# Projection and prompt mixing as one stage: block n projected in eight jobs on four PSUM banks, block n-1 mixed between the jobs

## The diff under test

One stage does both. Block n is projected in eight jobs on banks 0 to 3 (job 4 waits until job 0's bank is read, and so on, and job 0 of the next block for job 4). Between the jobs TensorE does the mixing of block n-1 in parts, on banks 4 to 7: scores after job 0, chunk mixing after job 2, its transposes after job 3, the softmax weights' transposes after jobs 4 and 5, the attention product after job 6. z without the gates stays in SBUF, in a ring of three blocks; only the gates of every block, and all of the sample's block, are stored. The scores' buffer and the transposed weights use the space of the weight pieces. The loops over blocks are unrolled, x of block 1 is loaded during the weight load, the sample's block is no longer given to the mixing of scores and chunks, and the barrier between the two stages is gone. ScalarE and VectorE take block 0's banks, as before, when they are through with all the weight pieces.

```diff
--- before.py
+++ after.py
-def project_stage(nc, a):
...
-def mix_prompt_stage(nc, a):
...
+def project_and_mix_stage(nc, a):
...
+    PIECE, SLOTS, RING = W_PIECE, 4, 3
...
+    JOBS = 8
...
+        piece = s.sb("piece", [P, SLOTS * KT * PIECE])
+        xt = s.sb("xt", [P, KT, P])
...
+        z, gates = s.sb("z", [P, RING, ZG]), s.sb("gates", [P, ZW - ZG])
...
+        yc, yt = s.sb("yc", [P, CW]), s.sb("yt", [P, 8, P])
...
+        parts = piece[:].rearrange("p (s k c) -> p s k c", s=SLOTS, k=KT)
+        sc = piece[:, 0:HEADS * 2 * P].rearrange("p (h t) -> p h t", h=HEADS)
+        prT = piece[:, HEADS * 2 * P:HEADS * 4 * P].rearrange("p (h t) -> p h t", t=P)
+        onehot = yc[0:BUCKETS, 0:TOEP]
+        early = yt[:].rearrange("p k t -> p (k t)")
+        rev, outside = early[0:HEADS, 0:TOEP], early[0:HEADS, 512:512 + TOEP]
...
+                    if j == 2 * SLOTS:
+                        load_x(1)
+                        sp.dma_start(gain[:], a.c_ln_g).then_inc(const_loaded, 16)
+                        sp.dma_start(shift[:], a.c_ln_b).then_inc(const_loaded, 16)
+                sp.wait_ge(bias_made, 1)
+                sp.dma_start(a.rev, rev.unsqueeze(1).broadcast_to([HEADS, P, TOEP])).then_inc(bias_stored, 16)
+                for dst, src in ((ident, a.c_ident), (ws, a.wsT), (tril, a.c_tril), (bs, a.bsT), (sink, a.sink_rows)):
+                    sp.dma_start(dst[:], src).then_inc(mix_loaded, 16)
+                sp.wait_ge(bias_stored, 16)
+                sp.dma_start(bias[:, :, P:2 * P], toeplitz(P)).then_inc(mix_loaded, 16)
+                for n in range(NB + 1):
+                    if n + 2 <= NB:
+                        load_x(n + 2)
+                    if n == 1:
+                        sp.wait_ge(biased, 1)
+                        sp.dma_start(bias[:, :, 0:P], toeplitz(0)).then_inc(left_loaded, 16)
+                    if n == NB - 1:
+                        sp.wait_ge(read[1], n + 1)
+                        sp.dma_start(a.k_prompt, z[:, n % RING, ZKV:ZKV + KVW]).then_inc(outs_stored, 16)
+                        sp.dma_start(a.v_prompt, z[:, n % RING, ZKV + KVW:ZU]).then_inc(outs_stored, 16)
+                    if n == NB:
+                        for job in range(3):
+                            sp.wait_ge(read[job], n + 1)
+                        sp.wait_ge(v_ready, n + 1)
+                        sp.dma_start(a.z[n + 1, :, 0:ZG], z[:, n % RING]).then_inc(outs_stored, 16)
+                    if mixed(n):
+                        sp.wait_ge(ycT_read, n)
+                        sp.wait_ge(ya_read, n)
+                        sp.dma_start(a.yT[:, :, (n - 1) * P:n * P], yt[:]).then_inc(y_stored, 16)
+                    sp.wait_ge(gates_ready, n + 1)
+                    sp.dma_start(a.z[n + 1, :, ZG:ZW], gates[:]).then_inc(gates_stored, 16)
+                sp.wait_ge(gates_stored, 16 * (NB + 1))
+                sp.wait_ge(y_stored, 16 * NB)
+                sp.wait_ge(outs_stored, 3 * 16)
...
+                def project(n, job):
+                    slot, r, bank = n % 2, rows_of(n), job % 4
+                    if job == 0:
+                        pe.wait_ge(x_ready, n + 1)
+                    if job >= 4:
+                        pe.wait_ge(read[job - 4], n + 1)
+                    elif n > 0:
+                        pe.wait_ge(read[job + 4], n)
+                    if n == 0:
+                        pe.wait_ge(w_ready, w_cols[job][1] // PIECE)
...
+                    mm.then_inc(full[job], 1)
+                def scores(n):
+                    pe.wait_ge(read[0], n + 1)
+                    pe.wait_ge(k_ready, n + 1)
+                    if n == 0:
+                        pe.wait_ge(zeroed, 1)
+                        pe.wait_ge(bias_made, 1)
+                    else:
+                        for q in range(4):
+                            pe.wait_ge(prT_read[q], n)
+                        pe.wait_ge(ya_read, n)
...
+                def gmlp(n):
+                    pe.wait_ge(biased, n + 1)
+                    pe.wait_ge(v_ready, n + 1)
+                    if n == 0:
+                        pe.wait_ge(ws_ready, 1)
...
+                def weights_columns(n, part):
+                    if part == 0:
+                        pe.wait_ge(normed, n + 1)
+                    else:
+                        pe.wait_ge(ycT_read, n + 1)
+                    for q in (2 * part, 2 * part + 1):
...
+                pe.wait_ge(bias_loaded, 48)
+                pe.matmul(ps[0:HEADS, 7, 0:TOEP], table[:], onehot, start=True, stop=True).then_inc(bias_full, 1)
+                for n in range(NB + 1):
+                    for job in range(JOBS):
+                        project(n, job)
+                        if mixed(n):
+                            if job == 0:
+                                scores(n - 1)
+                            elif job == 2:
+                                gmlp(n - 1)
+                            elif job == 3:
+                                gmlp_columns(n - 1)
+                            elif job == 4:
+                                weights_columns(n - 1, 0)
+                            elif job == 5:
+                                weights_columns(n - 1, 1)
+                            elif job == 6:
+                                attend(n - 1)
...
+                def high_x(n):
+                    act.wait_ge(x_loaded, 16 * (n + 1))
+                    if n > 1:
+                        act.wait_ge(full[JOBS - 1], n - 1)
+                    act.activation(xh[:, n % 2], xt[:], ACT.Copy).then_inc(x_high, 1)
+                def gate(n, j):
+                    r = rows_of(n)
+                    if j == 0 and n > 0:
+                        act.wait_ge(gates_stored, 16 * n)
+                    act.wait_ge(full[4 + j], n + 1)
+                    act.activation(gates[:r, 512 * j:512 * j + 512], ps[:r, j, :], ACT.Tanh, scale=0.5 / SW).then_inc(read[4 + j], 1)
...
+                high_x(0)
+                for j in range(PIECES):
+                    act.wait_ge(w_loaded[j % SLOTS], 16 * (j // SLOTS + 1))
+                    act.activation(wh[:, :, j * PIECE:(j + 1) * PIECE], parts[:, j % SLOTS], ACT.Copy, scale=SW).then_inc(w_high, 1)
+                for n in range(NB + 1):
+                    r = rows_of(n)
+                    if n < NB:
+                        high_x(n + 1)
+                    if n == RING - 1:
+                        act.wait_ge(zeroed, 1)
+                    if n >= RING - 1:
+                        act.wait_ge(ya_full, n - 1)
+                    act.wait_ge(full[0], n + 1)
+                    act.activation(z[:, n % RING, 0:QW].rearrange("p (j t) -> p j t", j=4)[:, :, :r], four(0)[:, :, :r],
+                                   ACT.Copy, scale=1.0 / SW).then_inc(read[0], 1)
+                    if mixed(n):
+                        exponentials(n - 1)
+                    act.wait_ge(full[2], n + 1)
+                    act.activation(z[:r, n % RING, ZU:ZV], ps[:r, 2, :], ACT.Copy, scale=1.0 / SW).then_inc(read[2], 1)
+                    gate(n, 0)
+                    if mixed(n):
+                        weights_columns(n - 1, 0)
+                        weights_columns(n - 1, 1)
+                    gate(n, 1)
+                    gate(n, 2)
+                    if mixed(n):
+                        attended(n - 1)
+                    gate(n, 3)
+                    act.drain().then_inc(gates_ready, 1)
...
+                def keys_and_values(n):
+                    r = rows_of(n)
+                    if n >= RING - 1:
...
+                def maxima(n):
+                    if n == 0:
+                        dve.wait_ge(mix_loaded, 6 * 16)
+                        for g in range(CG):
+                            last = dve.tensor_tensor(ws[:, g, :], ws[:, g, :], tril[:], ALU.mult)
+                        last.then_inc(ws_ready, 1)
+                    if n == 1:
+                        dve.wait_ge(left_loaded, 16)
...
+                dve.wait_ge(const_loaded, 32)
+                dve.wait_ge(zeroed, 1)
+                dve.drain()
+                for n in range(NB + 1):
+                    if n < NB:
+                        low_x(n + 1)
+                    if mixed(n):
+                        maxima(n - 1)
+                    keys_and_values(n)
+                    if mixed(n):
+                        gmlp(n - 1)
+                        softmax(n - 1)
+                    normalized(n)
+                    if mixed(n):
+                        columns(n - 1)
...
 def build(nc, a):
-    project_stage(nc, a)
-    mix_prompt_stage(nc, a)
+    project_and_mix_stage(nc, a)
...
```

More of the change, by code:

```diff
@@ L160, in project_stage @@
         stats, mv, rstd = s.sb("stats", [P, 1, 6]), s.sb("mv", [P, 2]), s.sb("rstd", [P, 1])
         power = s.sb("power", [P, 1])
-        ps = s.psum("ps", [P, 8, 512])
+        bias = s.sb("bias", [P, HEADS, 2 * P])
```

(153 more changed lines are left out.)

141 lines of the change are left out of this document (37 added, 104 removed).

## The computation

```python
q, k, v, cu, cv, ga, gc = split_in(xp @ w_in[i])
cv = layer_norm(cv, c_ln_g[i], c_ln_b[i])
ya = attn_prompt(q, k, v, attn_sinks[i], bias_p, mask_p)   # softmax with sinks and relative bias over 2 x 128 keys
yc = chunk_prompt(cu, cv, c_ws[i], c_bs[i])                # u * (tril(ws) @ v + bs), in chunks of 128
xp = finish_layer(xp, p_prompt[i], ya, yc, ga, gc, *shared)
```

## Baseline

| | |
|---|---|
| median of 3 runs | 3468.56 us (3465.32 to 3472.82) |
| the profiled execution's own time | 3467.56 us |
| its span | 3465.7 us |
| busy share of the span: PE, PEld, DVE, ACT, POOL | 89%, 60%, 71%, 24%, 35% |
| granted TensorE clock, mean | 0.942 |
| HBM traffic | 751.52 MB read, 93.19 MB written |

### Its profile

How to read it: one execution, slowest core, us unless ns; L and a number is a source line. 1 busy time by engine, 2 the same in 40 slices (tenths; PEclk the granted TensorE clock), 3 DMA queues, 4 the chain that set the end, 5 groups by cost and what they waited for, 6 DMA issues and landing times.

```text
span 3465.7 us, 52968 instructions
## 1 busy us (share of the span) xinstructions
PE 3069.0 (89%) x21424; PEld 2084.5 (60%) x21424; DVE 2450.1 (71%) x4417; ACT 820.8 (24%) x1175; POOL 1226.0 (35%) x867
## 2 busy tenths in 40 slices
PE   5799966489999728867999999999999999999995
PEld 2455565267888625544666666666666666666663
DVE  4111155238988868875888888888798888888887
ACT  3111023211121124432222222222222222222221
POOL 0000000022222000004666666666565555555563
PEclk9899978599999969978999999999999999999998
DMA  7211133556666449989999999999899999989984
GB/s 223 79 59 59 77 115 107 191 174 212 217 204 208 133 151 223 227 208 318 332 318 326 318 319 327 321 325 318 300 355 320 325 320 324 320 319 324 318 310 147
DMA packets 474303, 846.58 MB, mean 244 GB/s; under 512 B 242280, under 2 KB 270224, under 8 KB 470480
## 3 DMA queue, kind: packets, MB, share of 16 engines
q1 hardware_dynamic: 363488, 440.79, 38.7%
q0 software_dynamic: 110592, 402.70, 33.7%
HBM read 751.52 MB, written 93.19 MB: 244 GB/s over the span
## 4 chain that ended last, share of the span: by engine, by line
PE 51%; DMA 1%; DVE 1%; POOL 0%; SPq 0%; issue 0%; ACT 0%; DVEq 0%; POOLq 0%
PE experts_ps L1695 26%; PE experts_ps L1682 25%; DMA ahead_ut<-in_uT 1%; POOL ahead_room L1773 0%; DVE ahead_room L1806 0%; SPq L1629 0%; DVE ahead_room L1847 0%; DVE experts_ul L1786 0%; ACT experts_uh L1715 0%; DVE experts_hl L1880 0%; DVE experts_hf L1872 0%; DVE ahead_room L1823 0%; POOLq L1616 0%; DVE experts_stats L1826 0%; POOL experts_rstd L138 0%
## 5 line engine op out<-in xcount | busy, mean ns | idle before, releaser
L1767 POOL DMA_INDIRECT ahead_room<-in_u_rows,experts_place x384 | 556.2, 1448 | 369.0 <-DVE experts_dot L1806 281.1
L1682 PE MATMUL experts_ps<-ahead_xh,experts_uh 128*128 128x352 f16 x2048 | 641.9, 313 | 34.0 <-DVE experts_ul L1786 34.0
L1767 POOL DMA_INDIRECT ahead_room<-in_v_rows,experts_place x384 | 510.5, 1329 | 389.5 <-DVE experts_yg L1811 300.5
L1695 PE MATMUL experts_ps<-experts_hh,experts_vh 128*128 128x352 f16 x2048 | 640.8, 313 | 2.2 <-DVE experts_vl L1791 2.2
L1682 PE MATMUL experts_ps<-ahead_xl,experts_uh 128*128 128x352 f16 x2048 | 641.9, 313 | 0.0
L1682 PE MATMUL experts_ps<-ahead_xh,experts_ul 128*128 128x352 f16 x2048 | 641.6, 313 | 0.0
L1695 PE MATMUL experts_ps<-experts_hl,experts_vh 128*128 128x352 f16 x2048 | 640.8, 313 | 0.0
L1695 PE MATMUL experts_ps<-experts_hh,experts_vl 128*128 128x352 f16 x2048 | 640.7, 313 | 0.0
L1811 DVE SCALAR_TENSOR_TENSOR experts_yg<-ahead_room,experts_hs,experts_yg 128x1024 f32<-128x1024 f32 x384 | 469.7, 1277 | 3.1 <-DMA ahead_room<-in_v_rows,experts_place 3.0
L1806 DVE CUSTOM_DVE_ANT_0 ahead_room<-ahead_room,experts_xg 128x1024 f32<-128x1024 f32 x384 | 450.1, 1219 | 19.8 <-DMA ahead_room<-in_u_rows,experts_place 19.8
L1739 ACT ACTIVATE experts_act_a<-experts_ps 128x704 f32<-128x704 f32 x128 | 96.9, 757 | 1291.8 <-PE experts_ps L1682 1291.8
(11 more groups left out here) (250 smaller groups left out, 4388.1 us busy)
## 6 DMA issues: line engine op xcount, KB each, us to landing
finish_wq<-in_wq SPq DMA_DIRECT2D x36, 2048.0 KB, 9.8
ahead_ut<-in_uT SPq DMA_DIRECT2D x128, 512.0 KB, 8.3
ahead_room<-in_v_slices SPq DMA_DIRECT2D x128, 512.0 KB, 6.8
experts_g<-scratch_g SPq DMA_DIRECT2D x128, 352.0 KB, 5.9
scratch_g<-ahead_room SPq DMA_DIRECT2D x10, 4096.0 KB
scratch_z<-project_z SPq DMA_DIRECT2D x10, 1984.0 KB, 7.1
project_piece<-in_w_in SPq DMA_DIRECT2D x30, 512.0 KB, 4.9
mix_za<-scratch_z SPq DMA_DIRECT2D x10, 960.0 KB, 5.0
```

Of the source, the lines that this page charges most:

```text
L1682: mm = pe.matmul(ps[:, 2 * (e % 2) + c, 0:CH], w[:, e % 2, k, :], x[:, k, c * CH:(c + 1) * CH], start=k == 0 and j == 0, stop=k == KT - 1 ...
L1695: mm = pe.matmul(ps[:, 4 + 2 * (w % 2) + c, 0:CH], v[:, w % 2, m, :], h[:, turn % 2, m, c * CH:(c + 1) * CH], start=m == 0 and j == 0, sto ...
L1767: pool.indirect_dma_start(fetched[:, slot], None, u_rows if q < HALF else v_rows, bass.IndirectOffsetOnAxis(ap=place[:, b, k:k + 1], axis= ...
```

## Forecast, written ahead of the run

The prediction took the kernel, where the change acts, as bound first by TensorE, then by a chain. Terms -169 + 94 - 13 + 12 + 9 = -67 us, shaded to -63, gave 3406 us, range 3386 to 3430.

## Measured

New time over old: 0.9699, so faster.

| | before | joined stage |
|---|---|---|
| median | 3469.62 us (3465.32 to 3472.82) | 3365.84 us (3364.36 to 3368.5) |
| ratio to before | | 0.9699, interval 0.9688 to 0.9711 |
| span of the profiled execution | 3465.7 us | 3362.6 us |
| mean granted TensorE clock | 0.942 | 0.952 |
| HBM read, written | 751.52 MB, 93.19 MB | 741.56 MB, 83.30 MB |

The slices of the page first: the row of nines of TensorE now reaches without a hole from the second slice to the fifth, and the half-empty slices of the old mixing are gone.

A forecast was written before the change was run, and what follows sets the result against it.

The forecast's parts named there:

- TensorE bounds the projection, a chain the mixing: Two-stage kernel: TensorE busy 321.64 of 323 us in projection; in the mixing only 114.48 of 146 us, at clock 0.82.
- The stretch behind the projection goes, -169 us: From the projection's last eviction (427.1) to the sample's first load (596.25 us): this stretch is removed, -169 us.
- the tail that stays: At the joined stage's end: the last gates' store and the barrier add +9 us.
- The start, -13 us: At block 1, x comes early, -33 us; block 0's jobs 4 to 7 wait for ScalarE's weight pieces, +20 us.
- The mixing on TensorE's row, +94 us: On TensorE's projection row: mixing of eight blocks, 8/9 of 114.48 us, between 102 and 84 us, taken as +94.
- the waits of jobs for banks and biases, +12: In the joined stage: first mixing waits for biases' round trip through HBM, jobs briefly for banks; +12 us.
- The strongest way to the other side: Inside every block, TensorE waits out the old mixing chain: eight waits of 10 us, 3486 us; slower had chance 0.03.
- the shading for fp32 parts between fp16 jobs: In the joined stage, fp32 products between fp16 jobs may cost more than alone: sum shaded from -67 to -63 us.

## Looking back

### Why the forecast had the direction and the mechanism right, and the size of two terms wrong

**The main cause.** The kernel became 104 us faster mainly because the chain of the mixing (scores, maxima, exponentials, sums, transposes, product) no longer has a time of its own. Two stages spent 104.8 to 596.2 us, 491 us, on eight blocks' projections, a gap of 18 us without a matmul and the mixing; the joined stage spends 89.9 to 496.5 us, 407 us, in 392 of which TensorE is busy for 391.41 us at full clock. By stretches the 100 us that this part gains are three things: the mixing cost 146 us and now adds 79 us to TensorE's row (67 us), the gap of barrier and loads between the stages is gone (18 us), and block 1 starts earlier (15 us).

Runs bear on the first and the last of these, and on the traffic. With the same joined stage, but the mixing done in one piece behind each block, the kernel took 3476.36 us, 110 us more: TensorE then waits for VectorE three times a block, 10.4 us together, its clock falls to half in between, and the mixing takes 23.5 us a block instead of 9.8. So the order within a block is what makes the mixing cheap. With the repaired start alone, in the two-stage kernel, it took 3440.04 us, 28 us less than before. With the removed traffic put back into the joined stage it took 3367.86 us, no measurable difference. The 18 us of the gap are read from the trace; no run takes them away alone. Nor does one give the nine passes back that the old stage made through scores and chunk mixing, where the joined one makes eight: that ninth pass is a part of the 67 us, not measured apart.

**TensorE bounds the projection, a chain the mixing: right.** The forecast read this from the stretches of before (321.64 of 323 us busy at clock 0.99; then 114.48 of 146 us at 0.82), and the run with the mixing in one piece shows the chain directly.

**The stretch behind the projection goes, -169 us: right.** From the start of the last eviction to the next stage's first load it was 169.7 us; now it is 6.0. For the last gates' store and the barrier, the tail that stays, the forecast put +9, without a row for it; it measured those 6.0.

**The start, -13 us: right.** The hole of 33 us in front of block 1 went. In part its place was taken by jobs 4 to 7 of block 0 (a job fills one bank, an eighth of a block's projection), which now wait for ScalarE to be through with the weights: 23.2 us without a matmul, and they start at 67.8 us. Block 1 starts 15 us earlier. In the two-stage kernel, whose block 0 has all eight banks, the repaired start let the stage end 27.5 us earlier; the joined stage keeps only 15 of that, as it has four banks and a ScalarE that takes none before the last weight piece.

**The mixing on TensorE's row, +94 us, and the waits of jobs for banks and biases, +12: this is the step that failed.** Together they are +79 us and not +106. Both errors point the same way.

- The mixing's matmuls cost 9.8 us a block at full clock, 78 us for eight. The forecast took 8/9 of the old stage's busy time of 114.48 us, which is 102 us as it stood and 84 us if all of it scaled with the clock of 0.82, and went to the middle. All of it scales. In the old stage the 32 records of one block's scores and the 16 transposes of its weights ran once at full clock and, a block later, once in good part at half (start, duration, count; then the two stretches of the transposes, with the granted clock third from the end):

```profile
509.60 3.50 PE L418 MATMUL mix_ps<-mix_za 64*128 64x128 f32 x32
513.30 1.94 PE L449 MATMUL mix_ps<-mix_ident,mix_sc 128*128 128x128 f32 x16 [0.21 <-DVEq L535]
...
526.14 5.24 PE L418 MATMUL mix_ps<-mix_za 64*128 64x128 f32 x32
531.31 3.45 PE L449 MATMUL mix_ps<-mix_ident,mix_sc 128*128 128x128 f32 x16
...
513.30:515.17 1.87, 1.86 (x16) 1.71 (x16) 1.84 (x4) 1.09 (x2) 0.00 (x0) 1.00 0.04 9
531.31:534.68 3.37, 3.37 (x17) 3.21 (x16) 3.15 (x5) 1.19 (x2) 0.00 (x0) 0.54 0.00 0
```

  Taken in slices of 1 us, 43 of the 114.48 us were spent at half clock, and busy time multiplied by the clock adds up to 91 us (an estimate of the same work at full clock). The share of 8/9 was a slip the other way: the old stage made nine passes through scores and chunk mixing, but only eight through transposes and attention (its 780 matmul records are 9 x 44 and 8 x 48), so what fell away is 5 us at full clock and not a ninth. That leaves 86 us against the 78 measured. The last 8 us are, as an estimate, the ends of bursts: in busy time the scores last 3.50 us, but the next job's first matmul starts 3.43 us after theirs. So the forecast's own 84 us was near the mark, in part because its slips offset each other, and the step to +94 was the error. The parts' cost could have been had ahead of time from start to start, from rows at full clock: near 515 us the attention product's fp32 matmuls started 0.22 us apart, as they do now. Nor do the parts cost more for standing between fp16 jobs, for which the forecast had added 4 us.
- The waits are zero. The profile has no wait of TensorE between the start of block 1 and the end of the stage. Four banks are enough: a job of 24 matmuls takes 5.2 us (jobs 0 and 1 together 9.4), so a bank is needed again 15 us or more after it was filled, and each was read by then. The biases, sent through HBM and needed by the first maxima, and the x queued behind them come late (ScalarE waits 9.0 us for that x), but TensorE has block 1's jobs 1 and 2 to do meanwhile. With the scores' matmuls issued twice each block took 2.9 us more, the whole time of the second set, which it would not if such waits set the pace.

The Trainium skill's page "FP8 and Floating Point Precision", in "TensorE Precision Notes", says that a true fp32 matmul makes four passes through the array. The trace agrees: fp16 matmuls of 128 columns start 0.055 us apart at full clock here, and sixteen fp32 ones of the scores take 3.43 us, 0.214 us each, about four times as much.

**The strongest way to the other side: fell.** It had TensorE wait out the old chain inside every block. The order of work was made so that each link of the chain has a job or two beside it: in the block looked at, VectorE's bias and maxima (149.3 to 154.8 us) and ScalarE's exponentials (154.9 to 159.0) run beside jobs 1 and 2 (149.2 to 158.3), the sum and the scaling (from 160.7) beside job 3. That this is the order's doing and no matter of course is what the run with the mixing in one piece shows, in which that very case comes true: three waits of 10.4 us together a block, where the forecast had said 10. That its total is near too (3476 us, forecast 3486) is partly luck, as it stands on a base 40 us too high and leaves out the 3.3 us a block that the lower clock costs.

**The remainder.** The forecast is 40 us off: 27 from the failed step (94 + 12 against 79), 2 from the start, 4 from the tail, 4 from the shading for fp32 parts between fp16 jobs, and 3.3 in the stages behind, which run the same code. Where those 3.3 us came from stays open; the runs of before alone lie 7.5 us apart.

### What to carry to other kernels

A stage that is bound by a chain through several engines, and a stage before it that is bound by TensorE, can come close to TensorE's own work once the chain's links are laid between the other stage's jobs. Here the mixing then costs 9.8 us a block; joined but left in one piece behind each block it cost 23.5, and the kernel was no faster than with two stages. Take what the moved matmuls will cost from start to start at the clock they will then run at, not from busy time in a stage whose clock is at half for a part of it. Count the passes of each part, too, before taking a share of a stage. And ask whether a cheap repair gives part of the gain: two transfers issued earlier were worth 28 us to the two-stage kernel, of which the joined one keeps 15.

### What the runs showed of the hardware that I had not expected

- While one store at the start is under way, the bias rows repeated for 128 partitions (1.5 MB), everything behind it in the queue comes late. In the joined stage four small loads then take about 5 us each to be issued at all, and the bias load, which has to wait for that store, goes out 33 us after it (93.77 for 60.72); x, queued behind, is waited for. Meanwhile the transfers move little: 52 GB/s at a DMA share of 0.45 from 85 to 90 us. TensorE doesn't feel it here, but it did in the kernel before, where block 1's x stood behind that store and the store of the block of zeros. That the store is what slows the issues is inferred from the times; no run takes it away.

```profile
60.72 0.84 SPq L226 DMA_DIRECT2D scratch_rev<-project_yt  x1
61.60 9.28 SPq L228 DMA_DIRECT2D project_ident<-in_c_ident  x1
70.92 5.01 SPq L228 DMA_DIRECT2D project_ws<-in_wsT  x1
...
93.77 0.39 SPq L230 DMA_DIRECT2D project_bias<-scratch_rev  x1
```

- The granted clock stayed at 1.00 over 392 us of matmuls without a gap, fp16 and fp32 mixed. With the mixing in one piece it was 1.00 in a block's projection and lower in its mixing, 0.71 in the block shown and 0.64 in the next two. There it fell to 0.50 at about 201 us, after 40.6 us of projection at full clock, 3.5 us of scores, 2.7 us idle and at the end of 1.2 us of chunk mixing, and rose again near 214.5 us, after 4.5 us of transposes and products at half clock without a break.
